# Sixteen held-back cache copies in place of four

**Trace summary.** The page is one execution under the profiler, slowest core; times in us unless marked ns, Lnnn a source line. Parts: engine busy times, 40 slices in busy tenths (PEclk is TensorE's granted clock), DMA queues, the critical chain, the costliest instruction groups (busy, mean ns, idle before and its releaser), DMA issues.

```text
span 2726.0 us, 47005 instructions; the slowest of 8 cores (2689.7 to 2726.0 us)
## 1 busy us (share of the span) xinstructions
PE 2507.6 (92%) x14560; PEld 1216.0 (45%) x14560; DVE 1834.7 (67%) x3255; ACT 1581.4 (58%) x2682; POOL 697.4 (26%) x1266
## 2 busy tenths in 40 slices
PE   6589999999979999989999999969997999999897
PEld 3255544544435554544444444435443444444343
DVE  3834787748774578754888468854885748874891
ACT  4744557655674454755558455764565745594551
POOL 1401562113231166201322123211231113221130
PEclk9789999999989999989999999989998999999898
DMA  7678788999879878789988999899999999889795
GB/s 160 104 139 159 135 160 136 196 172 167 133 121 201 161 135 154 137 193 190 161 152 166 179 202 155 134 193 178 174 155 175 187 200 165 150 151 192 144 153 139
DMA packets 148882, 440.08 MB, mean 161 GB/s; under 512 B 30368, under 2 KB 48672, under 8 KB 148256
## 3 DMA queue, kind: packets, MB, share of 16 engines
q0 software_dynamic: 103968, 335.65, 74.8%
q1 hardware_dynamic: 44672, 101.42, 12.9%
HBM read 734.18 MB, written 46.56 MB: 286 GB/s over the span
## 4 chain that ended last, share of the span: by engine, by line
PE 71%; DMA 10%; ACT 5%; issue 5%; DVE 5%; POOL 3%; SPq 1%; DVEq 0%; ACTq 0%; POOLq 0%
PE ps L619 66%; DMA wslot<-wdn_r 3%; DMA xin<-xp 2%; DMA biasp<-nbias 2%; PE ps L635 2%; DMA wslot<-wup_r 1%; POOL cvs L1601 1%; ACT Sb L1133 1%; PE ps L763 1%; POOL tmps L1599 1%; ACT L900 1%; DMA xin<-xspill 1%; PE ps L811 1%; DMA wslot<-win_r 1%; DMA biass<-biass 1%
## 5 line engine op out<-in xcount | busy, mean ns | idle before, releaser
L619 PE MATMUL ps<-h,wslot 128*128 128x512 bf16 x6272 | 1442.2, 384 | 33.0 <-DMA wslot<-win_r 13.2
L619 PEld LDWEIGHTS ps<-h,wslot 128*128 128x128 bf16 x6272 | 605.6, 99 | 743.2 <-issue 75.9
L1281 DVE SCALAR_TENSOR_TENSOR cvr<-ps,smalls,cvr 128x512 f32<-128x512 f32 x1024 | 700.2, 746 | 137.3 <-ACT cvr L1015 136.0
L1015 ACT ACTIVATE cvr<-ps,smalls 128x512 f32<-128x512 f32 x512 | 395.8, 780 | 271.8 <-PE ps L619 268.9
L619 PE MATMUL ps<-A,wslot 128*128 128x512 bf16 x2048 | 464.2, 385 | 35.9 <-DMA wslot<-wdn_r 27.1
L619 PEld LDWEIGHTS ps<-A,wslot 128*128 128x128 bf16 x2048 | 201.3, 99 | 284.6 <-issue 59.9
L1505 POOL DMA_DIRECT2D wslot<-wup_r x256 | 139.6, 548 | 556.4 <-PE ps L619 544.5
L1233 DVE TENSOR_TENSOR mbuf<-mbuf,rstd 128x512 f32<-128x512 f32 x128 | 82.6, 688 | 144.5 <-ACT rstd L928 144.5
L1176 ACT ACTIVATE sgt<-ps 128x512 f32<-128x512 f32 x128 | 75.7, 595 | 175.7 <-PE ps L619 172.7
L1293 DVE TENSOR_TENSOR A<-cvr 128x1024 bf16<-128x1024 f32 x128 | 168.7, 1319 | 11.0 <-ACT cvr L1026 11.0
L912 ACT ACTIVATE sq<-ps 128x512 bf16<-128x512 f32 x128 | 76.1, 595 | 149.9 <-PE ps L619 149.7
(11 more groups left out here) (163 smaller groups left out, 2699.6 us busy)
## 6 DMA issues: line engine op xcount, KB each, us to landing
wslot<-wup_r POOLq DMA_DIRECT2D x256, 512.0 KB, 10.1
wslot<-win_r POOLq DMA_DIRECT2D x144, 512.0 KB, 13.4
wslot<-wdn_r POOLq DMA_DIRECT2D x128, 512.0 KB, 8.5
xspill<-mbuf SPq DMA_DIRECT2D x48, 512.0 KB, 8.8
xin<-xspill SPq DMA_DIRECT2D x48, 512.0 KB, 12.6
xin<-xp SPq DMA_DIRECT2D x32, 512.0 KB, 13.2
wslot<-wlo_r POOLq DMA_DIRECT2D x32, 512.0 KB, 10.1
wslot<-wao_r POOLq DMA_DIRECT2D x32, 512.0 KB, 9.6
```

The lines of the kernel that those rows point to most:

```text
L619: r = e.matmul(out(t), lhs(k), rhs(k), start=(k == 0), stop=(k == nk - 1))
L1015: e.activation(out=cvr[:, r, vg, 0:TP], in_=t[:, :], func=AF.Identity, scale=taps(l, 2, jj), bias=tapb(l, jj)).then_inc(cv_ok.tick(s, j, v ...
L1281: x = e.scalar_tensor_tensor(out=o, in0=t[:, :], scalar=taps(l, k, jj), in1=o, op0=ALU.mult, op1=ALU.add)
```

**Starting point.**

- time, three runs: 2734.87 us median (2727.81 to 2762.95)
- span of the profiled execution, slowest core: 2726.0 us (cores from 2689.7 to 2726.0)
- TensorE matmul busy: 92% of the span
- VectorE, ScalarE, GpSimd busy: 67%, 58%, 26%
- chain that ended last: 71% TensorE, 10% DMA, 5% ScalarE, 5% VectorE, 5% issue
- software queue (weights): 74.8% of 16 DMA engines' span, 335.65 MB
- hardware queue (SyncE's transfers): 12.9%, 101.42 MB
- `wslot<-wup_r`, `wslot<-wdn_r`, issue to landing: 10.1 and 8.5 us, median
- matmuls in 20 us, 2024 to 2044, 2044 to 2064, 2064 to 2084 us: 93, 71, 30
- granted clock in the same three: 1.00, 0.96, 0.70
- DMA share in the same three: 1.01, 1.11, 0.93
- TensorE waits for `wslot<-wdn_r`, whole span: 27.1 us, of which 16.0 from 1755 to 1840 us and 11.1 from 2040 to 2110 us
- 2260 to 2300 us, among slot 7's `up` items: 187 matmuls, TensorE busy 40.00 of 40 us, DMA share 1.02
- 100 to 140 and 140 to 180 us, slot 0: TensorE busy 23.48 and 32.96 of 40 us, DMA share 0.54 and 0.87

**Computes.**

```python
def _mixer(h, lru_h0, lru_conv_prev, k_cache, v_cache, ...):
    xr, q, k, v, g = jnp.split(h @ w_in, [c0, c1, c2, c3], axis=-1)
    ...
        kk = jnp.concatenate([k_cache.astype(k.dtype), k], axis=1)      # 128 old rows, 4 new
        vv = jnp.concatenate([v_cache.astype(v.dtype), v], axis=1)
        ...
        k_state, v_state = kk[:, -WINDOW:], vv[:, -WINDOW:]             # the last 128 of 132
    merged = jax.nn.sigmoid(g_lru) * (lru_out @ w_lru_o) + jax.nn.sigmoid(g_attn) * (attn @ w_attn_o)
    return merged @ w_out, h_last, conv_state, k_state, v_state

def _conv_ffn(h, prev, w_up, conv_w, conv_b, w_down):
    u = h @ w_up
    u, conv_state = _causal_dwconv(u, prev, conv_w, conv_b)
    val, gate = jnp.split(u, 2, axis=-1)
    return (jax.nn.gelu(gate, approximate=True) * val) @ w_down, conv_state
```

**Change tried.** Each 124-row copy is split into four of 31 rows (16 samples x 31 rows x 1 KB, 496 KB). The sixteen copies are placed in slot 0 (six), 4 (two), 5 (three), 6 (three) and 7 (two). Ahead of each SyncE waits until TensorE has finished a named PSUM tile: `("q", 0, 5)` is the projection `q:5` of slot 0, `("S", 3, 1)` and `("T", 0)` are scores and transposed probabilities of slot 0's attention waves, `("u", 4, 8, 1)` is the second tile of `up:8` in slot 4. The four copies in slots 5 and 6 behind `down:4` and `lscan:0` are gone.

```diff
     (   # slot 0
-        "lexpa:2 q:4 ats:1 lexpm:2 il:0 il:1 cast:3 ls1 lscan:2 ate:0 q:5 q:6 ats:2 ate:1 il:2 gate:3 ls2 ls3 lexpa:3 ats:3 lscan:3 att:0 q:7 att:1 "
+        "lexpa:2 q:4 ats:1 lexpm:2 il:0 il:1 cast:3 ls1 cache:0 lscan:2 ate:0 q:5 cache:1 q:6 ats:2 ate:1 il:2 gate:3 ls2 ls3 lexpa:3 cache:2 ats:3 lscan:3 att:0 cache:3 q:7 cache:4 att:1 cache:5 "
     (   # slot 4
-        "... up:7 up:8 "
+        "... up:7 up:8 cache:6 "
-        "... up:19 xrh:1 up:20 xr:3 up:21 ..."
+        "... up:19 xrh:1 up:20 cache:7 xr:3 up:21 ..."
     (   # slot 5: behind up:8, up:16, up:24
-        "... ate:0 lexpa:2 cast:3 down:4 cache:0 lexpm:2 ats:1 "
+        "... cache:8 ... cache:9 ... cache:10 ... down:4  lexpm:2 ats:1 "
     (   # slot 6: behind up:8, up:16, up:24
-        "... lexpm:0 cast:1 lscan:0 cache:1 xr:5 "
+        "... cache:11 ... cache:12 ... cache:13 ... lscan:0 xr:5 "
     (   # slot 7: behind up:8, up:20
+        "... cache:14 ... cache:15 ..."
...
+PIECES = [("q", 0, 5), ("q", 0, 6), ("S", 3, 1), ("T", 0), ("q", 0, 7), ("T", 1),
+          ("u", 4, 8, 1), ("u", 4, 20, 1), ("u", 5, 8, 1), ("u", 5, 16, 1), ("u", 5, 24, 1),
+          ("u", 6, 8, 1), ("u", 6, 16, 1), ("u", 6, 24, 1), ("u", 7, 8, 1), ("u", 7, 20, 1)]
...
-        def cache(s, l):
-            e.dma_start(out=o_sk[l][:, 0:124, :], in_=ck[l][:, 4:128, :]).then_inc(cache_out.tick(l, "k"), 16)
-            e.dma_start(out=o_sv[l][:, 0:124, :], in_=cv[l][:, 4:128, :]).then_inc(cache_out.tick(l, "v"), 16)
+        def cache(s, n):
+            l, v, r = n // 8, n // 4 % 2, n % 4 * 31
+            dst, src = ((o_sk, ck), (o_sv, cv))[v]
+            sp.wait_ge(banks.filled.at(*PIECES[n]))
+            e.dma_start(out=dst[l][:, r:r + 31, :], in_=src[l][:, r + 4:r + 35, :]).then_inc(cache_out.tick(n), 16)
```

**Forecast.** TensorE, busy 92% of the span, was taken to bound the kernel. From 2735 us, 47 were taken off for the gaps in slots 5 and 6 and 4 added for slot 0, giving 2692 us, range 2677 to 2714.

**After the run.** Faster: a run takes 1.1% less time than it did.

| | before | after |
|---|---|---|
| time | 2733.64 us median (2727.81 to 2762.95) | 2704.28 us median (2701.31 to 2709.89) |
| ratio of the undisturbed runs | | 0.9891, 95% interval 0.9874 to 0.9909 |
| span of the profiled execution, slowest core | 2726.0 us (core 1) | 2699.8 us (core 5) |
| cores | 2689.7 to 2726.0 us | 2671.3 to 2699.8 us |

The kernel is 29 us faster, a gain of 1.1%. It was forecast as 43 us.

What follows compares the result with a forecast made beforehand.

Steps and rivals of the forecast that it cites:

- main mechanism: Slots 5 and 6: paired 1984 KB copies delay weight blocks from 8.5 us to 35.9 and 32.5, so TensorE waits.
- the two gaps are worth 47 us: Slots 5 and 6: TensorE loses about 29 and 18 us behind the copy pairs; nearly all 47 us goes.
- ten pieces in the up stretches cost nothing: Up stretches: weights land in 10.1 us, ring tile returns in 24, so single 4 us pieces cost nothing.
- slot 0 costs 4 us: Slot 0: six pieces, 23 us of transfers within about 80 us where TensorE is short of work, cost 4 us.
- The feared way to the other side: Up stretches: without slack at DMA share 1.02, each piece delays weights 4 us, 64 for sixteen, giving 2752 us.

**Why the prediction was right in its main mechanism and too large in its size.**

The program runs in nine stretches, called slots 0 to 8; in slots 1 to 7 a long run of `up` items (the first weight matrix of the feed-forward part) comes first. Every figure of a slot is the median of eight cores, unless said otherwise.

**The main cause.** The kernel became 29 us faster (2733.6 to 2704.3 us, ratio 0.9891) because the copies of old cache rows are no longer queued at one moment beside the stream of weights. Before, two copies of 1984 KB went out together in slot 5 and again in slot 6; weight blocks issued then landed after 32 to 36 us in place of 8.5, TensorE stood idle and its granted clock fell to 0.70 over 20 us. Without any copies, slots 5 and 6 are 21.8 and 16.6 us shorter (323.4 and 318.2 against 301.6 us each), and the whole kernel has a ratio of 0.9871. With sixteen pieces of 496 KB, the ten of slots 4 to 7 held apart, it is 0.9891, so the change has most of what can be had from this output.

**The split and the holds each fail alone.** The same small pieces put back to back in the old places gave 1.0007, no gain at all. Pieces in the new slots but without the waits gave 0.9976 (0.9950 to 1.0003): two or three went out at once behind 2048 KB of stores, TensorE was idle for 8.8 of 40 us and the clock fell to 0.88. Whole copies, one per slot and held, gave 1.0049, slower than before: one weight block was out for 27.2 us where its tile, one of a ring of seven, is needed again after 24 (seven blocks of 3.4 us of matmuls), and each copy cost 11 to 14 us. In the stretches of `up` items only small and apart together work. Pieces held apart inside the old places were not run, so what the new places add by themselves is not shown.

**The step "the two gaps are worth 47 us" was mis-sized.** The prediction took 18 us for the gap of slot 6 and 29 for that of slot 5. It is 38.4 us by the medians of eight cores, about 35 by time (the ratio 0.9871 without copies). Slot 6, counted from missing matmuls as 18 us, was 16.6. Slot 5 was taken as 29 us from a slot of 329.5 us on one core; the eight cores show 319.3 to 329.5 with a median of 323.4, so the gap was 22. The slowest core was read as if it were typical.

**What the prediction left out of the gaps.** It knew only late weight blocks. In slot 5 of the kernel before the 128 KB bias tiles of the attention, issued by SyncE like the copies, were late as well: VectorE waited 9.7 to 15.8 us for them on the eight cores, against 0 to 6.5 without copies. By the mean of the cores TensorE waited 5.7 us more behind VectorE there, beside 11.0 us more for weights. Both waits went with the pair of copies, so the omission changes the account of the gap and not the way to close it.

**The step "ten pieces in the up stretches cost nothing" failed.** It reasoned that a block that lands in 10 us and is needed after 24 has 14 us to spare, and a piece takes 4. The slots with pieces came out 2.2, 3.7, 3.6 and 1.8 us above those without copies, 11.3 us in all or 1.1 per piece; with the six of slot 0 left out the ten came to 8.4, good to some 3 us in the sum. TensorE's idle time in the stretches of `up` items rose from 2.2 us a core without copies to 10.4 with all pieces and 9.2 with the ten alone, which is 0.7 to 0.8 us a piece. By time the whole set of pieces costs some 5 us (0.9891 against 0.9871, the intervals overlapping) and the ten alone some 12 (0.9914 against 0.9871, intervals apart). So about 1 us each. The trace of the kernel after shows how: on its slowest core 11 waits for `up` weights, 8.5 us together, none over 1.6, where the median landing is still 11.8 us. A median landing does not show the slack of the block that comes last; and the DMA share in these stretches leaves little room (0.96 to 1.02 without copies, 0.98 to 1.03 with pieces). With waits that short the clock stayed at 1.00 in 28 of 32 stretches of `up` items (eight cores, slots 4 to 7), so a piece mostly costs its wait and no more.

**The step "slot 0 costs 4 us" failed the other way.** With its six pieces left out the kernel was not faster (0.9914 against 0.9891, the intervals overlapping). TensorE there is short of other things (busy 23.5 of 40 us at a DMA share of 0.54 before), and the six went out where the engines had room. The prediction gave them about 80 us; they went out within 25, up to three at a time, and even so cost nothing that shows.

**The feared way to the other side**, every piece delaying the weights by its full 4 us and 64 us in all, did not come: a piece in the stretches of `up` items cost about 1 us, a quarter of that. For larger amounts the price comes near: an undivided copy of 1984 KB, four pieces' worth, cost 11 to 14 us against 16 by that count.

**How the terms meet the sum.** Forecast: 47 saved, 4 given back, 43 net. Measured by slots: 38 saved, 11 given back in slots 4 to 7, 27 net; by time 29. The 4 us that slot 0 did not cost hid a part of what the other two terms missed.

The weights and the copies go out on different queues (software and hardware) and yet hold each other up. By the Trainium skill's page DMA: Bandwidth & Descriptors, section Queues, rings and completion order, each DMA engine takes turns between the queue rows it has work for, a packet at a time. The traces agree in kind: one of two weight blocks issued at 2037 us of the kernel before landed 25.0 us later, at 2062, while the copies of slot 6 (issued at 2044 us, 18.8 us or more to landing) were out, and blocks issued beside copies landed two to four times as late (27.2 to 35.9 us for the blocks named above).

That the clock falls behind a wait is in the rows: 1.00 where the longest wait was 1.6 us, 0.88 and 0.74 in 20 us with waits of 7.7 and 7.8 us, and 0.70 behind the pair of slot 6. There it is 0.50 from 2074 to 2082 us, half of full speed, after TensorE had been idle from 2068 us on. The Trainium skill's page TensorE: Matmul & The Clock Gate, Part 1, names the two levels as 1.2 and 2.4 GHz and an idle array as what brings the lower one; this case's windows agree with the order of events. The clock was the smaller part: about 2.8 us of 18 in the gap of slot 6 on the slowest core, and 4.4 of 20.0 and 3.9 of 16.2 us in slots 5 and 6 by the mean of eight cores.

What stays open: whether 496 KB is the best size. Four sizes of burst were seen in slots 4 to 7 (496, 992 to 1488, 1984 and 3968 KB), with costs of about 1, 6 to 11, 11 to 14 and 16 to 25 us; nothing smaller was run. The second kind went out right behind 2048 KB of stores and the last in another part of the slot, so these are not costs of size alone.

**What to carry to other kernels.**

Where a stream of weights keeps the DMA engines full, look at what is queued at one moment, measured against the time that the ring of tiles covers: cut the other transfer, and hold the parts apart by events of the engine that consumes the stream. Here either alone gave nothing clear of the noise (1.0007 and 0.9976). Where the engines had room (a DMA share of 0.54), three pieces at once cost nothing that shows. Price a gap on all cores and against a run without the cause, not on the slowest core alone. When a transfer is moved from one burst to many places, put a small cost on each place where the stream keeps the engines full: at a DMA share of 1.0 a piece of 496 KB cost about 1 us here, with 14 us between the median landing and the need.

**What was not expected of the hardware.**

- The cost of a copy in a full stretch is not in proportion to its bytes: 496 KB held apart cost about 1 us, four times as much at once 11 to 14 us. With pieces no wait on the slowest core was over 1.6 us; with a whole copy TensorE waited 11.0 us, and the clock fell as well (0.74).
- The moment of issue mattered more than the slot: the same pieces in the same slots were 23 us dearer (0.9976 against 0.9891) when they followed the spill stores at once and not one by one, 31 to 48 us apart.
- Copies on SyncE's queue delayed small transfers too: in slot 5 of the kernel before one 128 KB bias tile took 26.9 us to land on core 2, where the median is 8.8 us.
